# The fifth folded slab of the conditioning product moves from TensorE to VectorE, in a tile freed by the S5 states

## The chip, the cores and the metric

One Trainium2 chip, 8 NeuronCores. Every core runs the same program on its own window of the sequence, with nothing exchanged between them. The metric is the device time of one launch in microseconds, that is the time of the slowest core.

A core has five engines that run side by side and meet only at semaphores: TensorE (PE, matmuls into PSUM banks), VectorE (DVE), ScalarE (ACT), GpSimd (POOL) and SyncE (SP), which here does nothing but issue the loads of the weights. Each engine works its instructions off in program order.

## The reference

One layer of a hybrid decoder trunk on x [1, 512, 1024], conditioned on one vector c. What matters here is where the conditioning enters and what the three mixers need:

```
def adaln(c, w, b):
    m = silu(c) @ w + b              # [1, 1024] @ [1024, 3072]
    shift, scale, gate = split(m, 3)

shift, scale, gate = adaln(c, mix_mod_w, mix_mod_b)
h = rmsnorm(x, mix_pre_g) * (1 + scale) + shift
y = token_mixing(h, ...)     # sparse attention (top-k), S5 state space, gated linear attention (GLA)
x = x + gate * rmsnorm(y, mix_post_g)
shift, scale, gate = adaln(c, ffn_mod_w, ffn_mod_b)
h = rmsnorm(x, ffn_pre_g) * (1 + scale) + shift
x = x + gate * rmsnorm(conv_ffn(h, ...), ffn_post_g)
```

All of `silu(c) @ w` is known from the start, since c does not depend on x. The first two thirds of the mixer's product are wanted at once. The other eight slabs of 512 columns ("folded slabs" f0 to f7: shift and scale of the FFN in f0 to f3, the mixer's gate in f4 and f5, the FFN's gate in f6 and f7) are wanted much later, and the kernel works them off in between.

## The kernel before, in words

**Tiles and stages.** A core computes 64 tokens of its own, with all 512 tokens of its window for keys, values and states. Weights come from HBM as panels of [128, 2048] floats (1024 KB each), in 96 loads. The stages on TensorE, in order: norm and first conditioning, projection u (S5 input), the indexer, k, the S5 states, v, the S5 output (in two parts) around the own tokens' q, then gkq (GLA's keys and queries), gv (GLA's values), gr, the attention with the GLA and the gates gl0 to gl2 as fillers, the three branches, the output projection, and the FFN. The large projections run as three products of split numbers (`PARTS`): ScalarE writes the high part of a panel (`top(p)`, [128, 2048]), and VectorE or, from gkq on, GpSimd writes the low part (`low_part`, four pieces of 512 columns, TensorE waits for each).

**The loads.** SP walks the list `EARLY`: for each panel it waits until the place it goes to is free (`panel_free` of the panel before it in that place), then issues the load. Behind `EARLY` come the 59 panels of `LATE` (from gl0 on). The list is strictly in order: a wait of one panel holds all those behind it. Around the change it reads v+1, f3, f3+1, f4, f4+1, q, q+1, gkq, gkq+1, gv, f5, f5+1, gr+1, gv+1, f6, f6+1, gr. Places 0 to 3 are the four of the ring; before, f1 to f6 use places 1 and 2, q places 0 and 1, gkq places 2 and 3.

**A folded slab on TensorE** (`rows_of`, `gemv_panel`): two panels, four matmuls each, with four column groups at once, into the PSUM bank `slow`; ScalarE copies the 512 partial rows (`rows_copy`), and TensorE adds them up across partitions with a vector of ones (`folded`), which ScalarE copies to its place. f3 and f4 go between the token tiles of v (`in_v`): f3 in the first half, f4 in the second.

**A folded slab on VectorE** (`row_sums_of`, for those in `BY_VECTOR`): eight passes over [128, 512], one TENSOR_SCALAR and seven SCALAR_TENSOR_TENSOR, weight times a column of c plus the sum so far; TensorE then only does `folded`. Before, f5 and f6 are done so: f5 behind the log-sigmoid of the GLA gates, f6 behind the cumulative sums.

**VectorE around the change:** scan and states of the S5 layer, ending in two copies of `xst` to `xpair` (these signal `state_ready`); 16 rounds of top-k (`topk`); the mask (`mask_ready`); then GLA gates, f5, cumulative sums (`keep` is their multiplier, written by GpSimd), f6, GLA products, attention.

**The tile r1** (4160 columns) holds `zst` in columns 0 to 2047 and `xst` from 2048, until `state_ready`; later `gv` (0 to 2047), `ktok` and `tail`.

Of the kernel before, what the change touches and what calls it, by code (L numbers as in the profile page):

```python
# [26 lines left out]
BW = 512  # L27
# [9 lines left out]
NC = T // GC  # L37
# [41 lines left out]
def panels_of(*names):  # L79
# [7 lines left out]
         [PAN["gv"], PAN["f5"], PAN["f5"] + 1, PAN["gr"] + 1, PAN["gv"] + 1, PAN["f6"], PAN["f6"] + 1, PAN["gr"]])  # L87
EARLY_SLOTS = {PAN[name] + i: s[i] for names, s in ((("f1", "f2", "f3", "f4", "f5", "f6"), (1, 2)), (("gkq",), (2, 3)),
                                                    (("q",), (0, 1)), (("k", "v", "gv"), (0, 3)), (("u",), (12, 3)),
# [53 lines left out]
FOLDS, GROUPS, GW = 8, 4, 32  # L143
BY_VECTOR = (5, 6)
VECTOR_PANELS = [PAN[f"f{i}"] + half for i in BY_VECTOR for half in range(2)]
# [49 lines left out]
def build_program(nc):  # L195
# [19 lines left out]
    with ctx:  # L215
# [198 lines left out]

        def row_sums(i):
            return r_ph[:, BW * ((i + 1) % 2):BW * ((i + 1) % 2) + BW]

# [6 lines left out]
        def panel_at(p):  # L424

            region, first = next((r, f) for r, f in ((r3, 14), (r2, 12), (ring, 0)) if slot(p) >= f)
            return region[:, PW * (slot(p) - first):PW * (slot(p) - first) + PW]
# [95 lines left out]
        @block.sync  # L523
        def _(sp):
            for tt in range(NT):
                sp.dma_start(xtok[:, tt], x[P * tt:P * tt + P, :]).then_inc(x_in[tt], 16)
            for p in EARLY:
                if BEFORE[p] is not None:
                    panel_free(sp, BEFORE[p])
                elif p == PAN["gr"] + 1:  # L530
                    side_read(sp, SIDE["y"])
                sp.dma_start(panel_at(p), panels[p]).then_inc(panel_in[slot(p)], 16)
            for n, load in enumerate(LATE):
                at = LATE_AT[n]
                if LATE_BEFORE[n] is not None:
                    late_free(sp, LATE[LATE_BEFORE[n]])
                elif at < RING:
                    panel_free(sp, SLOT_PANELS[at][-1])
                elif at in BEHIND_TOKENS:
                    sp.wait_ge(acc_done, ACC["gv"] + NT)  # L540
                else:
                    sp.wait_ge(acc_done, ACC["o"] + 2 if at in BEHIND_MIXERS else ACC["oT"] + 1)
                src = late_source(load)
                dst = late_at(load)
                if len(src.shape) == 3:
                    dst = dst.rearrange("p (c n) -> p c n", c=2)
                sp.dma_start(dst, src).then_inc(panel_in[at], 16)
            sp.wait_ge(y_out_ready, 1)
            for c in range(2):
                sp.dma_start(out[:, BW * c:BW * c + BW], y_out[OWN * c:OWN * c + OWN, :]).then_inc(out_st, 16)  # L550
            sp.wait_ge(out_st, 32)
# [3 lines left out]
        def _(pool):  # L555
# [70 lines left out]
            for d in range(2):  # L626
                pool.tensor_copy(u_pair[:, :, d, d, :], ub[:, :, NM - NMO:NM].rearrange("p (g d) m -> p g d m", d=2)[:, :, d]
                                 ).then_inc(upair_ready, 1)
            for p in LOW_BY_POOL:
                low_part(pool, p, low_pool)  # L630


            side_copied(pool, SIDE["yT"])
            pool.memset(r3[:, 2048:2560], 0.0).then_inc(g_zero, 1)
            st.do(pool.memset(keep, 1.0))
            st.settle()
            pool.memset(keep.rearrange("p (c t) -> p c t", c=NC)[:, :, 0:1], 0.0).then_inc(g_zero, 1)
            for j in range(L):
# [28 lines left out]
        def _(act):  # L667
# [139 lines left out]
            for tt in range(NT):  # L807
                acc_copy(ACC["v"] + tt, v_sb[:, tt])
                if tt == 0:
                    folded(3)  # L810
            rows_copy(4)
            top(PAN["gkq"])
            act.wait_ge(toep_in, 16 * L)
            acc_copy(ACC["q"], qtok[:, :])
            folded(4)
            act.wait_ge(state_ready, 2)
# [18 lines left out]
            top(PAN["gv"] + 1)  # L835
            act.wait_ge(valid_here, 48)
            for tt in range(NT):
                acc_copy(ACC["gv"] + tt, gv[:, tt], scale=vcol[:, tt:tt + 1])
                if tt == 0:
                    folded(5)  # L840
# [168 lines left out]
        def _(dve):  # L1009
# [301 lines left out]
            def row_sums_of(i):  # L1311

                if i == BY_VECTOR[0]:
                    side_read(dve, SIDE["y"])
                elif i >= BY_VECTOR[0] + 2:
                    fold_done(dve, i - 2)
                for half in range(2):
# [16 lines left out]


            for a in range(2):
                n = SIDE["z"] + a
                side_read(dve, n)
                dve.wait_ge(f_abs, a + 1)
                ts(cum[:, a], side(n)[:, :], col("gate_b", a), 0.0, ALU.add, ALU.min).then_inc(side_out[n % 3], 1)  # L1340
# [4 lines left out]
            st.settle()  # L1345
            row_sums_of(5)
            dve.wait_ge(g_zero, 2)
# [202 lines left out]
        def _(pe):  # L1550
# [333 lines left out]
            def in_v(half, tt):  # L1884
                if tt == 0:
                    if half:
                        folded(3)
                    else:
                        states(1)
                elif tt % 2:  # L1890
                    rows_of(3 + half, tt // 2)

# [3 lines left out]
            tokens(ACC["q"], PAN["q"], h_own, NK, BW, every, True)  # L1896
            folded(4)
            s5_output((2, 3))
# [29 lines left out]
            def in_gv(half, tt):  # L1928
                if tt == 0 and half:
                    folded(5)  # L1930

            token_slab("gv", in_gv)
# [291 lines left out]
```

## Time and profile before

| what | us |
|---|---|
| time, median of 3 runs | 411.97 (411.35 to 413.17) |
| the profiled execution's own time | 412.43 |
| its span on the slowest core (core 7) | 410.7 |
| spans of all cores | 406.5 to 410.7 |
| TensorE busy | 383.5 (93%) |
| VectorE busy | 225.4 (55%) |
| ScalarE busy | 155.9 (38%) |
| GpSimd busy | 65.5 (16%) |

The rows below are all of core 7. The profiled execution's time is 1.7 us over its span and 0.46 us over the median of the runs. Start times count from the first instruction. In a timeline row, "[5.34 <-DMA ring<-panels]" says that the engine was idle for 5.34 us before it and that a load ended that. The program's names `r1`, `r2`, `r3` all read "r" in the profile, and every matmul written through the helper `mm` has line L1552, every copy of ScalarE line L671. A matmul on 32-bit floats appears as two records.

### The profile page before, as it was taken

The numbers are of one execution on the slowest core, as the hardware profiler recorded it, in microseconds if no ns is written. First come the engines' busy times: TensorE is split into PE (matmuls) and PEld (weight loads), VectorE is DVE, ScalarE is ACT, GpSimd is POOL, SyncE is SP. The second block draws the span as 40 slices with busy tenths as digits, with TensorE's granted clock in tenths as the row PEclk, the third lists the DMA queues.
The fourth block names the chain that finished last, engine by engine and source line by source line (L and its number), as shares of the span: only waits on it lengthen the run. The fifth ranks groups of instructions, "written<-read, shape, count | busy, mean of one in ns | idle before, by whom it ended". The sixth has DMA issues, their size and how long they took to land.

```text
span 410.7 us, 6831 instructions; the slowest of 8 cores (406.5 to 410.7 us)
## 1 busy us (share of the span) xinstructions
PE 383.5 (93%) x2722; PEld 219.7 (53%) x2722; DVE 225.4 (55%) x584; ACT 155.9 (38%) x291; POOL 65.5 (16%) x94
## 2 busy tenths in 40 slices
PE   0898999999989999998999999999999999999994
PEld 0665676677667675875633553555335333344531
DVE  1579599999999999929903301032222303333731
ACT  4733254532430114471246524653123215433630
POOL 1100324104007014738300000000500000000000
PEclk9899999999989999999999999999999999999999
DMA  8999997209874959352899999999999999999971
GB/s 219 326 325 326 331 337 227 105 2 183 226 227 159 309 179 336 135 211 102 247 270 327 340 341 332 338 309 340 322 338 336 304 330 335 340 341 322 299 283 26
DMA packets 21599, 109.66 MB, mean 267 GB/s; under 512 B 2336, under 2 KB 2480, under 8 KB 13888
## 3 DMA queue, kind: packets, MB, share of 16 engines
q1 hardware_dynamic: 19168, 103.03, 76.2%
q0 software_dynamic: 2256, 6.05, 6.4%
q8 instruction: 21, 0.34, 0.3%
q10 hardware_dynamic: 144, 0.15, 0.1%
q14 instruction: 10, 0.08, 0.1%
HBM read 106.47 MB, written 1.57 MB: 263 GB/s over the span
## 4 chain that ended last, share of the span: by engine, by line
PE 63%; DVE 22%; DMA 5%; ACT 5%; issue 3%; SPq 0%; DVEq 0%; ACTq 0%
PE bank L1552 59%; DVE r_ph L1325 3%; DMA ring<-panels 3%; DMA r<-x 2%; DVE r_tmp L1014 1%; PE bank L2121 1%; DVE r_tmp L1017 1%; DVE r_tmp L1015 1%; DVE r_tmp L1016 1%; DVE r_tmp L1164 1%; DVE work L1195 1%; DVE r L1169 1%; PE bank L1680 1%; DVE r_kv L1137 1%; ACT r_tmp L919 1%
## 5 line engine op out<-in xcount | busy, mean ns | idle before, releaser
L1527 DVE SCALAR_TENSOR_TENSOR r_tmp<-r_u,cols_sb,r_tmp 128x64 f32<-128x64 f32 x88 | 20.8, 281 | 28.8 <-ACT r_tmp L982 27.2
L1552 PE MATMUL bank<-h_hi_r,highs_r 128*128 128x512 f32 x80 | 32.5, 406 | 1.5 <-ACT h_hi_r L671 1.5
L1552 PE MATMUL bank<-ring,r_s 128*32 128x256 f32 (+2 forms) x192 | 30.9, 472 | 1.3 <-DMA ring<-panels 1.3
L1552 PE MATMUL bank<-h_lo_r,highs_r 128*128 128x512 f32 x80 | 31.5, 394 | 0.2
L1552 PE MATMUL bank<-r,r_kv 128*32 128x256 f32 (+2 forms) x256 | 31.1, 449 | 0.6 <-ACT r_kv L671 0.6
L1552 PE MATMUL bank<-highs_r,h_hi_r 128*128 128x512 f32 (+1 forms) x72 | 28.9, 401 | 0.9 <-POOL ring_r L517 0.7
L1552 PE MATMUL bank<-highs_r,h_lo_r 128*128 128x512 f32 (+1 forms) x72 | 28.0, 389 | 0.0
L1552 PE MATMUL bank<-ring_r,h_hi_r 128*128 128x512 f32 (+1 forms) x72 | 27.8, 386 | 0.0
L517 POOL TENSOR_TENSOR ring_r<-ring,highs_r 128x512 fp32r<-128x512 f32 x16 | 22.4, 1430 | 22.6 <-ACT highs_r L671 22.6
L1552 PE MATMUL bank<-h_hi_r,ring_r 128*128 128x512 f32 x64 | 25.1, 392 | 0.2 <-DVE ring_r L1147 0.2
L671 ACT ACTIVATE r_ph<-bank 128x512 f32<-128x512 f32 (+2 forms) x21 | 10.8, 520 | 30.9 <-PE bank L1552 28.3
L1552 PEld LDWEIGHTS bank<-r,r_kv 128*32 128x32 f32 (+2 forms) x256 | 13.2, 123 | 17.4 <-issue 13.6
L1552 PE MATMUL bank<-r_kv,r_ph 128*128 128x64 f32 (+2 forms) x96 | 21.9, 387 | 0.4 <-ACT r_ph L671 0.4
L671 ACT ACTIVATE highs_r<-ring 128x2048 fp32r<-128x2048 f32 (+1 forms) x12 | 17.8, 1482 | 9.6 <-DMA ring<-panels 9.6
L1552 PEld LDWEIGHTS bank<-ring,r_s 128*32 128x32 f32 (+2 forms) x192 | 11.4, 127 | 18.6 <-issue 15.0
L1552 PEld LDWEIGHTS bank<-h_hi_r,highs_r 128*128 128x128 f32 x80 | 15.0, 188 | 9.5 <-issue 6.7
L1552 PE MATMUL bank<-ring,r_kv 128*32 128x256 f32 (+1 forms) x168 | 19.9, 455 | 0.0
L671 ACT ACTIVATE r_kv<-bank 128x512 f32<-128x512 f32 (+1 forms) x16 | 9.2, 581 | 26.5 <-PE bank L1552 25.6
L1552 PEld LDWEIGHTS bank<-highs_r,h_hi_r 128*128 128x128 f32 x72 | 14.0, 194 | 7.6 <-issue 3.4
L1435 DVE CUSTOM_DVE_ANT_0 r_tmp<-bank,mb 128x512 f32<-128x512 f32 x8 | 5.4, 687 | 22.0 <-PE bank L1552 22.0
L1552 PEld LDWEIGHTS bank<-h_lo_r,highs_r 128*128 128x128 f32 x80 | 15.0, 188 | 4.1 <-DVE h_lo_r L1150 0.8
L1552 PEld LDWEIGHTS bank<-r_kv,r_ph 128*128 128x128 f32 (+2 forms) x96 | 12.8, 189 | 7.6 <-issue 5.9
(362 smaller groups left out, 730.4 us busy)
## 6 DMA issues: line engine op xcount, KB each, us to landing
ring<-panels SPq DMA_DIRECT2D x48, 1024.0 KB, 13.4
r<-panels SPq DMA_DIRECT2D x24, 1024.0 KB, 23.8
h_hi<-panels SPq DMA_DIRECT2D x8, 1024.0 KB, 23.3
h_lo<-panels SPq DMA_DIRECT2D x8, 1024.0 KB, 23.5
highs<-panels SPq DMA_DIRECT2D x8, 1024.0 KB, 24.3
r<-x SPq DMA_DIRECT2D x4, 512.0 KB, 9.0
u_dram<-r_u POOLq DMA_DIRECT2D x1, 1024.0 KB, 5.0
r_u<-u_dram POOLq DMA_DIRECT2D x8, 128.0 KB, 8.6
```

Of the source, the lines that this page charges most:

```text
L517: eng.tensor_tensor(low_at(p)[:, cut], panel_at(p)[:, cut], high_at(p)[:, cut].bitcast(F32), ALU.subtract).then_inc(signal, 1)
L671: act.activation(dst, src, ACT.Copy, scale=scale).then_inc(signal, 1)
L919: act.activation((junk, junk_h)[i], src, ACT.Square, accum_out=stat[:, first + i:first + i + 1]).then_inc(y_sq, 1)
L1014: st.do(tt_(t[0], ar, br, ALU.mult))
L1015: st.do(tt_(t[1], ai, bi, ALU.mult))
L1016: st.do(tt_(t[2], ar, bi, ALU.mult))
L1017: st.do(tt_(t[3], ai, br, ALU.mult))
L1137: ts(hT[:, k], hT[:, k], pre[:, k:k + 1], mod[:, k:k + 1], ALU.mult, ALU.add).then_inc(h_whole, 1)
L1325: ins = stt(row_sums(i), w, c, row_sums(i), ALU.mult, ALU.add)
L1435: dve.tensor_tensor_reduce(logit[:, i % 2], side(n)[:, :], mb, -(DH ** -0.5), 3.0e38, ALU.add, ALU.min, amax[:, i:i + 1]).then_inc(side_ou ...
L1527: stt(cb[:, j % 2, r, q], uT[:, j % 2, r, q, 2 - back:2 - back + OWN], col("conv_w", (2 - back) * 2 * NF + ch), cb[:, j % 2, r, q], ALU.mu ...
L1552: ins = pe.matmul(dst, w, moving, start=start, stop=stop, **kw)
```

## The change

- `BY_VECTOR` becomes (4, 5, 6): f4 is summed by VectorE too, into columns 1536 to 2047 of `r_tmp`. TensorE loses the eight matmuls of f4 in v, ScalarE the copy of its rows.
- f4's two panels get places 10 and 11, which are the two halves of `r1`. SP waits for `state_ready` before it loads the first of them.
- TensorE's `folded(4)` moves from behind q to the end of gv's first half; ScalarE's copy of it moves ahead of its copies of gv, and ScalarE waits there for VectorE to be through with both panels of f4 (gv overwrites the first).
- VectorE sums f4 and f5 right behind the mask, ahead of the GLA gates; f6 stays where it was. Its wait for the fold two slabs back is gone.
- GpSimd writes the GLA's zeros and `keep` ahead of its last low part, not behind it.

```diff
@@ EARLY_SLOTS
-EARLY_SLOTS = {... ((("f1", "f2", "f3", "f4", "f5", "f6"), (1, 2)), (("gkq",), (2, 3)),
+EARLY_SLOTS = {... ((("f1", "f2", "f3", "f5", "f6"), (1, 2)), (("f4",), (10, 11)), (("gkq",), (2, 3)),
...
-BY_VECTOR = (5, 6)
+BY_VECTOR = (4, 5, 6)
...
         def row_sums(i):
+            if i == BY_VECTOR[0]:
+                return r_tmp[:, 3 * BW:4 * BW]
             return r_ph[:, BW * ((i + 1) % 2):BW * ((i + 1) % 2) + BW]
...
         def panel_at(p):
-            region, first = next((r, f) for r, f in ((r3, 14), (r2, 12), (ring, 0)) if slot(p) >= f)
+            region, first = next((r, f) for r, f in ((r3, 14), (r2, 12), (r1, 10), (ring, 0)) if slot(p) >= f)
...
@@ sync
                 elif p == PAN["gr"] + 1:
                     side_read(sp, SIDE["y"])
+                elif p == PAN["f4"]:
+                    sp.wait_ge(state_ready, 2)
                 sp.dma_start(panel_at(p), panels[p]).then_inc(panel_in[slot(p)], 16)
@@ gpsimd
             for p in LOW_BY_POOL:
+                if p == LOW_BY_POOL[-1]:
+                    side_read(pool, SIDE["y"])
+                    pool.memset(r3[:, 2048:2560], 0.0).then_inc(g_zero, 1)
+                    st.do(pool.memset(keep, 1.0))
+                    st.settle()
+                    pool.memset(keep.rearrange("p (c t) -> p c t", c=NC)[:, :, 0:1], 0.0).then_inc(g_zero, 1)
                 low_part(pool, p, low_pool)
             side_copied(pool, SIDE["yT"])
-            pool.memset(r3[:, 2048:2560], 0.0).then_inc(g_zero, 1)
-            st.do(pool.memset(keep, 1.0))
-            st.settle()
-            pool.memset(keep.rearrange("p (c t) -> p c t", c=NC)[:, :, 0:1], 0.0).then_inc(g_zero, 1)
@@ scalar
-            rows_copy(4)
             top(PAN["gkq"])
             act.wait_ge(toep_in, 16 * L)
             acc_copy(ACC["q"], qtok[:, :])
-            folded(4)
...
             top(PAN["gv"] + 1)
             act.wait_ge(valid_here, 48)
+            folded(4)
+            act.wait_ge(vector_used, 2)
@@ vector
             def row_sums_of(i):
-                if i == BY_VECTOR[0]:
+                if i == BY_VECTOR[1]:
                     side_read(dve, SIDE["y"])
-                elif i >= BY_VECTOR[0] + 2:
-                    fold_done(dve, i - 2)
...
+            row_sums_of(4)
+            row_sums_of(5)
             for a in range(2):
                 n = SIDE["z"] + a
...
             st.settle()
-            row_sums_of(5)
             dve.wait_ge(g_zero, 2)
@@ tensor
-                elif tt % 2:
-                    rows_of(3 + half, tt // 2)
+                elif tt % 2 and not half:
+                    rows_of(3, tt // 2)
...
             tokens(ACC["q"], PAN["q"], h_own, NK, BW, every, True)
-            folded(4)
             s5_output((2, 3))
...
             def in_gv(half, tt):
-                if tt == 0 and half:
+                if half and tt == 0:
                     folded(5)
+                elif tt == 3 and not half:
+                    folded(4)
```

SP's queue before, from the load of f2+1 on (row 14 is v+1; row 15 holds f3, f3+1, f4, f4+1; row 16 is q, row 17 q+1 and gkq, row 18 gkq+1, row 19 gv):

```order
13 L532 DMA ring<-panels 128x2048 [waits gemv_used]
14 L532 DMA ring<-panels 128x2048 [waits acc_done]
15 L532 DMA ring<-panels 128x2048 [waits gemv_used] x4
16 L532 DMA ring<-panels 128x2048 [waits front_used]
17 L532 DMA ring<-panels 128x2048 [waits gemv_used] x2
18 L532 DMA ring<-panels 128x2048 [waits acc_done]
19 L532 DMA ring<-panels 128x2048 [waits front_used]
```

The same stretch of SP's queue now (row 15 holds f3, f3+1; rows 16 and 17 are f4 and f4+1, into `r1`; row 18 is q, row 19 q+1 and gkq, row 20 gkq+1, row 21 gv):

```order
15 L537 DMA ring<-panels 128x2048 [waits gemv_used] x2
16 L537 DMA r<-panels 128x2048 [waits state_ready]
17 L537 DMA r<-panels 128x2048
18 L537 DMA ring<-panels 128x2048 [waits front_used]
19 L537 DMA ring<-panels 128x2048 [waits gemv_used] x2
20 L537 DMA ring<-panels 128x2048 [waits acc_done]
21 L537 DMA ring<-panels 128x2048 [waits front_used]
```

The load of f4 has left the places that TensorE frees and waits for VectorE's states; q, q+1, gkq, gkq+1 and gv stand behind that wait.

TensorE before, from the end of v to the turn of q (row 337 is f4's second panel, 338 to 341 and 344 to 347 the S5 output, 342 q, 343 `folded(4)`):

```order
336 L1552 MATMUL bank<-highs_r,h_lo_r 128x512
337 L1552 MATMUL bank<-ring,cpad 32x512 x4
338 L1552 MATMUL bank<-r,r_tmp 32x128 x8
339 L1552 MATMUL bank<-r,r_ph 32x128 x8
340 L1552 MATMUL bank<-r,r_tmp 32x128 x8
341 L1552 MATMUL bank<-r,r_ph 32x128 x8
342 L1552 MATMUL bank<-ring,r_s 128x512 x8
343 L1552 MATMUL bank<-gemv,ones 1x512
344 L1552 MATMUL bank<-r,r_tmp 32x128 x8
```

TensorE now, the same stretch:

```order
335 L1558 MATMUL bank<-highs_r,h_lo_r 128x512
336 L1558 MATMUL bank<-r,r_tmp 32x128 x8
337 L1558 MATMUL bank<-r,r_ph 32x128 x8
338 L1558 MATMUL bank<-r,r_tmp 32x128 x8
339 L1558 MATMUL bank<-r,r_ph 32x128 x8
340 L1558 MATMUL bank<-ring,r_s 128x512 x8
341 L1558 MATMUL bank<-r,r_tmp 32x128 x8
```

f4's matmuls are gone from v, and its fold from behind q; the fold stands at row 469 now, behind the first half of gv.

VectorE before, from the last top-k round on (343 to 346 the mask, 347 and 348 the GLA gates, 349 and 350 f5, 351 the scans, 355 and 356 f6):

```order
346 L1309 TENSOR_SCALAR mb<-mb 128x512
347 L1340 TENSOR_SCALAR r<-bank,cols_sb 128x512 x2
348 L1344 TENSOR_TENSOR r<-r 128x1024
349 L1323 TENSOR_SCALAR r_ph<-ring,cpad 128x512
350 L1325 SCALAR_TENSOR_TENSOR r_ph<-ring,cpad,r_ph 128x512 x7
351 L1349 SCALAR_TENSOR_TENSOR r<-r 128x512 x2
```

VectorE now:

```order
346 L1316 TENSOR_SCALAR mb<-mb 128x512
347 L1328 TENSOR_SCALAR r_tmp<-r,cpad 128x512
348 L1330 SCALAR_TENSOR_TENSOR r_tmp<-r,cpad,r_tmp 128x512 x7
349 L1328 TENSOR_SCALAR r_ph<-ring,cpad 128x512
350 L1330 SCALAR_TENSOR_TENSOR r_ph<-ring,cpad,r_ph 128x512 x7
351 L1347 TENSOR_SCALAR r<-bank,cols_sb 128x512 x2
352 L1351 TENSOR_TENSOR r<-r 128x1024
353 L1355 SCALAR_TENSOR_TENSOR r<-r 128x512 x2
```

f4 and f5 stand between the mask and the GLA gates.

## Rows read from the trace of the kernel before

**Rows 1.** Page: GB/s moved in 40 equal slices of the span.

```profile
GB/s 219 326 325 326 331 337 227 105 2 183 226 227 159 309 179 336 135 211 102 247 270 327 340 341 332 338 309 340 322 338 336 304 330 335 340 341 322 299 283 26
```

**Rows 2.** Chain that ended last, 117 to 220: start us, us, piece.

```profile
118.82 43.00 PE bank L1552 x345
...
186.74 1.67 DVE r_ph L1325
...
205.70 11.15 DMA ring<-panels
```

**Rows 3.** TensorE's timeline, end of v to gkq+1: start us, us, engine, line, operation.

```profile
149.24 1.06 PE L1552 MATMUL bank<-ring,cpad 128*32 128x512 f32 x8
150.13 0.62 PE L1552 MATMUL bank<-r,r_tmp 128*32 128x128 f32 x16
...
151.99 7.13 PE L1552 MATMUL bank<-ring,r_s 128*128 128x512 f32 x16
...
162.16 0.47 PE L1552 MATMUL bank<-h_hi_r,highs_r 128*128 128x512 f32 x1
...
169.16 0.60 PE L1673 MATMUL bank<-ident,r_tmp 128*128 128x128 f32 x4
```

**Rows 4.** VectorE's timeline: last copies of the states; the mask.

```profile
145.10 0.88 DVE L1283 COPY r_ph<-r 64x512 f32<-64x512 f32 x2
...
172.86 1.40 DVE L1309 TENSOR_SCALAR mb<-mb 128x512 f32<-128x512 f32 x1
```

**Rows 5.** SP's timeline: issues of f4, f4+1, q, q+1; the first late loads.

```profile
129.42 14.62 SPq L532 DMA_DIRECT2D ring<-panels  x4
...
202.55 4.04 SPq L547 DMA_DIRECT2D ring<-panels  x3
```

**Rows 6.** DMA issues, 150.0 to 150.6 (gkq): count, KB each, us to landing.

```profile
ring<-panels SPq DMA_DIRECT2D x1, 1024.0 KB, 5.9
```

**Rows 7.** DMA issues, 136.0 to 136.3 (f4+1).

```profile
ring<-panels SPq DMA_DIRECT2D x1, 1024.0 KB, 7.3
```

**Rows 8.** DMA issues, 190 to 191 (f6).

```profile
ring<-panels SPq DMA_DIRECT2D x1, 1024.0 KB, 4.9
```

**Rows 9.** DMA issues, 371 to 373 (the last panel, issued at 371.89).

```profile
ring<-panels SPq DMA_DIRECT2D x1, 1024.0 KB, 28.4
```

**Rows 10.** ScalarE's timeline: high part of gkq.

```profile
156.31 1.91 ACT L671 ACTIVATE highs_r<-ring 128x2048 fp32r<-128x2048 f32 x1 [5.34 <-DMA ring<-panels]
```

**Rows 11.** GpSimd's timeline: low parts of gkq and of gv+1.

```profile
158.31 5.00 POOL L517 TENSOR_TENSOR ring_r<-ring,highs_r 128x512 fp32r<-128x512 f32 x4 [10.39 <-ACT highs_r L671]
...
186.19 6.73 POOL L517 TENSOR_TENSOR ring_r<-ring,highs_r 128x512 fp32r<-128x512 f32 x4 [8.30 <-ACT highs_r L671]
```

**Rows 12.** VectorE's timeline: seven of the eight passes of f6.

```profile
200.20 5.47 DVE L1325 SCALAR_TENSOR_TENSOR r_ph<-ring,cpad,r_ph 128x512 f32<-128x512 f32 x7
```

**Rows 13.** TensorE's timeline: gv's second half, gr, gl0, the last panel.

```profile
190.83 0.39 PE L1552 MATMUL bank<-highs_r,h_lo_r 128*128 128x512 f32 x1
...
195.20 1.02 PE L1552 MATMUL bank<-r_ph,ones 128*1 128x512 f32 x2 [1.25 <-DVE r_ph L1325]
196.14 0.50 PE L1552 MATMUL bank<-highs_r,h_hi_r 128*128 128x512 f32 x1
...
205.16 3.67 PE L1552 MATMUL bank<-ring,r_s 128*128 128x512 f32 x8 [0.54 <-DMA ring<-panels]
...
216.90 3.80 PE L1552 MATMUL bank<-ring,r_s 128*64 128x512 f32 x40 [0.76 <-DMA ring<-panels]
...
403.02 1.89 PE L1552 MATMUL bank<-ring,r_u 128*64 128x512 f32 x8
```

**Rows 14.** By stretch: PE, PEld, DVE, ACT, POOL busy, clock, DMA share, GB/s.

```profile
119.25:122.66 3.41, 3.41 (x10) 2.64 (x9) 3.17 (x6) 1.91 (x1) 0.00 (x0) 0.50 0.99 252
116.40:117.70 1.30, 0.00 (x1) 0.00 (x1) 1.30 (x2) 1.09 (x2) 0.00 (x0) 1.00 0.99 365
...
300.00:400.00 100.00, 98.84 (x833) 41.45 (x833) 32.12 (x125) 37.74 (x102) 0.00 (x0) 1.00 0.98 323
```

More of the change, by code:

```diff
@@ L87 @@
          [PAN["gv"], PAN["f5"], PAN["f5"] + 1, PAN["gr"] + 1, PAN["gv"] + 1, PAN["f6"], PAN["f6"] + 1, PAN["gr"]])
-EARLY_SLOTS = {PAN[name] + i: s[i] for names, s in ((("f1", "f2", "f3", "f4", "f5", "f6"), (1, 2)), (("gkq",), (2, 3)),
+EARLY_SLOTS = {PAN[name] + i: s[i] for names, s in ((("f1", "f2", "f3", "f5", "f6"), (1, 2)), (("f4",), (10, 11)), (("gkq",), (2, 3)),
                                                     (("q",), (0, 1)), (("k", "v", "gv"), (0, 3)), (("u",), (12, 3)),
```

## The prediction, made before the changed kernel ran

> **What bounds the kernel now.** I read the table of busy time first: TensorE is busy for 383.5 of 410.7 us, every other engine far less, so a microsecond taken from TensorE is worth one unless something else then ends last. The chain of waits says where that holds. From 118.82 on it is TensorE for 43 us; at 186.74 it is in VectorE's sum of f5; and at 205.70, when VectorE has left f6's second panel, it goes over to the load of gl0's second panel, which takes its place and holds TensorE until 216.9 [rows 2]. Behind that, TensorE is 98.8 of 100 us busy between 300 and 400 [rows 14], although DMA is nearly full too, at 299 to 341 GB/s in every slice from 216 to 390 [rows 1]. So two things must be watched in any change of the middle: TensorE's stops, and when panels are asked for and land. The last panel is issued at 371.89, lands 28.4 us later at 400.3 [rows 9], and is used at 403.02 [rows 13]. The late loads are 2.7 us ahead of TensorE there: little, but ahead.
>
> **The part that I take for decisive: what stands behind the new wait in SP's queue.** Before, f4 and f4+1 wait only for TensorE to leave f3; the loads of f4, f4+1, q and q+1 are issued between 129.42 and 144.04 [rows 5], so q is there when TensorE asks for it at 151.99 [rows 3]. Now f4 waits for the states. VectorE's last copy of them ends at 145.10 + 0.88 = 145.98 [rows 4], and it gets there no earlier than before, since nothing ahead of it changes. SP works in order, so f4, f4+1, q, q+1, gkq and gkq+1 all go out at 146.0 or just behind, in this order, and q is third instead of being issued some 10 us earlier. The queue stands idle while it waits.
>
> When they land: the first panel into an idle queue takes 5.9 or 7.3 us (4.9 in the quickest case) [rows 6 to 8]; I take 6.3. Each further one costs its bytes: 1.049 MB at the 325 to 341 GB/s of a full slice [rows 1] is 3.1 to 3.2 us; I take 3.2. That gives f4 152.3, f4+1 155.5, q 158.7, q+1 161.9, gkq 165.1, gkq+1 168.3.
>
> **TensorE up to q.** It loses f4's two panels in v, 1.06 us each [rows 3], 2.1 together, and arrives at q at 149.9 instead of 151.99. There it waits for q until 158.7: 8.8 us. q's two halves of 3.6 us (7.13 in all [rows 3]) end at 165.9, the second part of the S5 output takes 1.9 like the first (150.13 to 151.99 [rows 3]), and with the turn of q TensorE stands ready for gkq at about 168.2. The 2.1 us gained, and the fold of f4 that is taken away behind q, go into this wait and are worth nothing by themselves.
>
> **gkq is later still, by its own load.** Its high part takes ScalarE 1.9 us from landing (1.91 [rows 10]), its low part GpSimd 5.0 us in four pieces [rows 11]: 165.1 + 1.9 + 5.0 = 172.0, with 0.1 for the hops 172.1. TensorE's first group takes a piece at a time and ends 0.7 us behind the last one, at 172.8. The half has 24 matmuls of 512 columns and 12 of 256, in 7.0 us (162.16 to 169.16 [rows 3]), 0.233 a matmul of 512; 18 such units are left, 4.2 us, so it ends at 177.0. Before it ended at 169.16. **Term 1: +7.8 us.** gkq+1 (landed 168.3, low part done near 177) isn't waited for, as TensorE wants its last piece near 179.
>
> **gv.** The fold of f4 now stands in gv, where nothing hides it. The fold of f5 took 196.14 - 195.20 = 0.94 [rows 13]. **Term 2: +0.9.** In exchange the stops at the head of gv's second half go: 190.83 + 0.23 to 196.14 [rows 13] is 5.1 us, of which twelve matmuls are 2.8 and the fold 0.94, so 1.4 us were waiting for GpSimd's low part and for VectorE's f5. (The row's idle time of 1.25 before the fold isn't all a wait; records of matmuls are missing there.) Now f5 is summed earlier and the low part of gv+1, which took 6.73 instead of 5.0 beside f5 [rows 11], meets shorter work. **Term 3: -1.4.**
>
> **gr and gl0.** gr's panel is asked for when gv's first half is through, near 198.6, and lands before gv ends: the 0.54 of [rows 13] goes. f6 is summed by about 205, while gr ends near 218, so gl0's first two panels are in and the 0.76 of [rows 13] goes too. **Term 4: -1.3.**
>
> **VectorE.** Sixteen passes behind the mask, which ends at 174.26 [rows 4]. A pass takes 0.78 (5.47 for seven [rows 12]) and 1.67 beside a piece of GpSimd's low part [rows 2]; some six meet one (gkq+1 and gv), so f4 and f5 take 10 + 8 = about 17.5 us and end near 192. TensorE wants f4 at 199 and f5 at 202: covered by 7 us or more. Gates, scans and tail (7.6 us) and f6 (6.0) end near 205, covered by gr until 218. ScalarE's new wait for VectorE ahead of gv's copies is over by then. Were this cover gone, each microsecond would count in full. ScalarE loses one copy of 0.6 us off the path. GpSimd's zeros cost 1.1 us in an idle time of 8.3 us before gv+1's low part [rows 11]: nothing.
>
> **Late loads.** They start in earnest when gv ends, near 211.5, with two panels already in, against 202.55 with none [rows 5]. 202.55 + 2 x 3.3 is 209.2, so their stream is 2.4 us later while TensorE is some 6 later: its lead grows, and no new wait comes of it. Nothing there gives time back either, as TensorE is 98.8% busy [rows 14].
>
> **Sum:** 7.8 + 0.9 - 1.4 - 1.3 = +6.0 us. The profiled execution of 412.43 would become 418.4; from the median of 411.97, which is 0.46 lower, **418.0 us**.
>
> **TensorE's clock**, an unknown with two bounds. Between 116.4 and 117.7 TensorE ran nothing, and 119.25 to 122.66 went at half the clock, 0.50 or 1.2 GHz [rows 14], which costs 1.7 us of work. A stop of 8.8 us may bring this back once. Nothing of it shows if it falls into the stop or into q, since gkq waits for its low part anyway and has up to 2 us of room; 1.7 us if it falls behind. I take 0. The Trainium skill, "TensorE: Matmul & The Clock Gate", Part 1, says that a TensorE that has idled is set back to 1.2 GHz and must work itself up again; it speaks against any change that makes TensorE stop here, and the trace agrees in kind (0.50 behind the stop at 116.4).
>
> **Rivals.**
> 1. *The stop is cheaper.* The first panel lands in 4.9 and the others follow at 3.1 each: gkq at 163.3 instead of 165.1, all else equal. +4.2, 416.2 us. For it: the row of f6. Against it: rows 6 and 7, and several cores draw on the memory at once.
> 2. *The stop is dearer.* 7.3 us for the first, 3.3 for the others, gkq at 166.5, and the half clock exposed: +6.0 + 1.4 + 1.7, 421.1 us. With only the clock, 419.7.
> 3. *VectorE becomes the bound.* If all sixteen passes went at 1.67, f4 and f5 would end at 201 and f6 near 215; gl0's second panel would then land after 221 and could stop TensorE for up to 3 us: 421.0. It decides once f5 ends behind 202. Against it: GpSimd's low parts cover only some 10 us of the stretch. The Trainium skill, "SBUF — State Buffer", section "SBUF: two separate sides", calls the port pair that VectorE and GpSimd share an exclusive lock, where the loser waits for the whole instruction; by that, six passes would be 0.78 + 1.25 each, 2 us more in all, still covered, and the measured 1.67 stands in its place.
> 4. *Not slower: the loads behind the wait cost nothing.* The terms other than the stop are then what counts: 2.1 of v and 0.8 of the fold gone, +0.9 - 1.4 - 1.3, together -4.7, 407.3 us. It needs q to land by 149.9, 3.9 us after the states. The break-even is term 1 at 1.8 us: gkq landed by 159.1, five panels in 13 us, 1.7 us a panel behind the first, over 600 GB/s, where no slice shows more than 341 [rows 1]. Were the order of the queue other than SP's program says, this case would hold; that is also how the change would do what it says.
>
> **How the numbers follow.** The forecast 0.66; rival 1 0.12; rival 2 0.12; rival 3 0.03; rival 4 0.07. The low end takes in rival 1 with a margin for waits that TensorE has later and that could shrink, 414.8; the high end stops at 420.8, and leaves out rival 4 and the dearest of 2 and 3. A measurement of this kernel can tell about 0.5% from no change, that is 2.1 us. Faster by more: 0.05, most of rival 4. Within: 0.05, the rest of it and the lowest of rival 1. Slower by more: 0.90.
>
> **What would show each step.** f4's load issued at 146 with q's at its heels, where q's was issued at 136; a stop of TensorE of 8 to 9 us ahead of q's matmuls, put down to a load; q at 158 to 159; gkq's high part near 165, TensorE's stops in gkq's first group put down to GpSimd; the turn behind gkq's first half at 177; f4 and f5 summed by 192 without TensorE waiting for VectorE; no wait for a load at gr and gl0; from gl0 to the end the same length as before. I am wrong if q is there in time, if later stages shrink by more than 1 us, or if VectorE is waited for.

## The result, and the profile after

The changed kernel takes **420.05 us** (median of 4 runs, the lowest 418.67), against 412.57 for the kernel before on the same chip. The ratio of undisturbed runs is 1.0164, 95% interval 1.012 to 1.0207: **1.6% slower**, 6.8 us. Forecast were 418.0 us and a range of 414.8 to 420.8. The profiled execution took 419.19. In some comparisons a group of cores ran at a lower granted clock in one or more of the runs, of the kernel before as well (here in one of the four runs of each, without which the medians are 419.19 and 411.97): medians count those runs, ratios leave them out, and where too few were left I give single undisturbed runs, or the spans of undisturbed cores, and no ratio.

The page after is that of core 0, the slowest now (before, it was core 7 with 410.7):

```profile
span 417.4 us, 6808 instructions; the slowest of 8 cores (410.6 to 417.4 us)
PE 381.4 (91%) x2706; PEld 218.5 (52%) x2706; DVE 236.0 (57%) x592; ACT 154.8 (37%) x290; POOL 65.7 (16%) x94
PEclk9999999999999966999999999999999999999999
GB/s 199 323 352 339 329 344 234 40 84 126 236 261 113 21 294 295 198 273 130 227 204 322 351 341 338 344 313 332 332 353 335 297 346 346 344 345 314 324 181 25
```

TensorE works 2 us less and ends 6.7 us later. In the fourteenth slice (136 to 146 us), where [rows 1] has 309 GB/s, the loads stand nearly still at 21: that is SP waiting for the states. SP's timeline (as in [rows 5]) shows what goes out when the wait ends, and the table of DMA issues (as in [rows 6 to 8]) how long a panel took: f4, issued at 142.7 to 143.1, then f4+1 and q, issued by 144.0:

```profile
142.89 0.80 SPq L537 DMA_DIRECT2D r<-panels  x2
143.74 33.76 SPq L537 DMA_DIRECT2D ring<-panels  x7
...
208.81 4.04 SPq L552 DMA_DIRECT2D ring<-panels  x3
```

```profile
r<-panels SPq DMA_DIRECT2D x1, 1024.0 KB, 6.7
...
r<-panels SPq DMA_DIRECT2D x1, 1024.0 KB, 10.9
ring<-panels SPq DMA_DIRECT2D x1, 1024.0 KB, 13.9
```

TensorE's timeline, from the S5 output to gv's end and on to gl0 (as in [rows 3, 13]):

```profile
145.26 0.64 PE L1558 MATMUL bank<-r,r_tmp 128*32 128x128 f32 x16 [1.01 <-POOL r_tmp L632]
...
157.80 9.96 PE L1558 MATMUL bank<-ring,r_s 128*128 128x512 f32 x16 [10.59 <-DMA ring<-panels]
167.70 0.64 PE L1558 MATMUL bank<-r,r_tmp 128*32 128x128 f32 x16
...
170.00 0.48 PE L1558 MATMUL bank<-h_hi_r,highs_r 128*128 128x512 f32 x1
...
176.97 0.60 PE L1679 MATMUL bank<-ident,r_tmp 128*128 128x128 f32 x4
...
197.62 1.02 PE L1558 MATMUL bank<-r_tmp,ones 128*1 128x512 f32 x2
...
201.52 1.02 PE L1558 MATMUL bank<-r_ph,ones 128*1 128x512 f32 x2
...
210.77 3.59 PE L1558 MATMUL bank<-ring,r_s 128*128 128x512 f32 x8
...
222.62 3.80 PE L1558 MATMUL bank<-ring,r_s 128*64 128x512 f32 x40 [0.94 <-DMA ring<-panels]
...
230.13 1.94 PE L1558 MATMUL bank<-h_hi,r_s 128*64 128x512 f32 x8 [0.81 <-DMA h_hi<-panels]
```

A stop of 10.59 us has taken the place of none. gkq's two helpers idle behind it: ScalarE's high part and GpSimd's low part (as in [rows 10, 11]) ran at

```profile
163.44 1.91 ACT L678 ACTIVATE highs_r<-ring 128x2048 fp32r<-128x2048 f32 x1 [18.55 <-DMA ring<-panels]
```

```profile
165.43 5.04 POOL L520 TENSOR_TENSOR ring_r<-ring,highs_r 128x512 fp32r<-128x512 f32 x4 [20.63 <-ACT highs_r L678]
```

VectorE's timeline (as in [rows 4, 12]) holds what I had not looked for, an idle 6.74 us in the middle of the top-k:

```profile
141.99 0.88 DVE L1290 COPY r_ph<-r 64x512 f32<-64x512 f32 x2
...
167.81 2.95 DVE L1306 TENSOR_SCALAR r_u<-r_u,cols_sb 128x128 f32<-128x128 f32 x4 [6.74 <-PE bank L1558]
...
179.85 0.43 DVE L1316 TENSOR_SCALAR mb<-mb 128x512 f32<-128x512 f32 x1
...
181.75 8.18 DVE L1330 SCALAR_TENSOR_TENSOR r_tmp<-r,cpad,r_tmp 128x512 f32<-128x512 f32 x7
...
190.36 7.30 DVE L1330 SCALAR_TENSOR_TENSOR r_ph<-ring,cpad,r_ph 128x512 f32<-128x512 f32 x7
...
206.46 5.48 DVE L1330 SCALAR_TENSOR_TENSOR r_ph<-ring,cpad,r_ph 128x512 f32<-128x512 f32 x7
```

**Where the time went.** The table gives lengths on TensorE, from the first instruction of one stage to that of the next, as means over the eight cores of a profiled execution (in e1, over the four undisturbed cores). "S5 output to gkq+1" is the stretch of the stop; gv runs to gr's first matmul; gr includes the fold of f6, and "gl0" is from there to the transposes at L1950 (L1943 before). The predicted changes were worked out on core 7.

| stretch | before | after | predicted change | measured | e1 | e2 | e4 |
|---|---|---|---|---|---|---|---|
| S5 states, v | 35.0 | 33.2 | -2.1 | -1.9 | | 33.3 | 35.0 |
| S5 output to gkq+1 | 19.2 | 29.7 | +9.9 | +10.4 | 18.2 | 22.9 | 19.2 |
| gv | 27.0 | 24.3 | -1.0 | -2.7 | 26.7 | 25.2 | 24.5 |
| gr | 7.95 | 7.91 | 0 | 0 | | 7.95 | 7.91 |
| gl0 | 6.82 | 6.65 | -0.8 | -0.2 | 7.4 | 7.2 | 6.5 |
| end, mean of cores | 408.75 | 414.06 | +6.0 | +5.3 | | 409.18 | 404.50 |

What stands behind gl0 has the same length within 0.2. Ahead of the S5 states, where no version differs, e4's profiled execution is 0.9 us shorter than that of the kernel before and those of the other columns at most 0.4, so 0.9 us of e4's earlier end isn't its own doing. The slowest core lost more than the mean, 6.7 us: spans were 406.5 to 410.7 and are 410.6 to 417.4.

### The profile page after: what moved, and what is told of

Same layout as the page of the kernel before. It is cut to its first block, busy times and chain, and to the rows that moved or that the text cites. A ratio compares the mean times of both kernels' runs of the same rounds, so it can differ in the third digit from the quotient of the medians.

```text
span 417.4 us, 6808 instructions; the slowest of 8 cores (410.6 to 417.4 us)
## 1 busy us (share of the span) xinstructions
PE 381.4 (91%) x2706; PEld 218.5 (52%) x2706; DVE 236.0 (57%) x592; ACT 154.8 (37%) x290; POOL 65.7 (16%) x94
## 4 chain that ended last, share of the span: by engine, by line
PE 41%; DMA 4%; DVE 4%; ACT 2%; issue 1%; SPq 0%; ACTq 0%
PE bank L1558 38%; DMA h_hi<-panels 4%; DVE r_ph L1330 1%; PE bank L2128 1%; ACT r_tmp L926 1%; PE bank L2023 1%; PE bank L1686 1%; DVE r L1355 1%; DVE r L1351 0%; ACT L901 0%; ACT L878 0%; DVE r L1363 0%; DVE r_kv L1484 0%; ACT r_ph L678 0%; ACT r_u L878 0%
## 5 line engine op out<-in xcount | busy, mean ns | idle before, releaser
L1558 PE MATMUL bank<-ring,r_s 128*32 128x256 f32 (+2 forms) x192 | 33.7, 488 | 11.5 <-DMA ring<-panels 11.5
L1558 PEld LDWEIGHTS bank<-ring,r_s 128*32 128x32 f32 (+2 forms) x192 | 12.5, 133 | 30.3 <-issue 26.5
L1558 PE MATMUL bank<-h_hi_r,ring_r 128*128 128x512 f32 x64 | 25.1, 392 | 0.2 <-DVE ring_r L1154 0.2
L1558 PEld LDWEIGHTS bank<-r_kv,r_ph 128*128 128x128 f32 (+2 forms) x96 | 12.8, 189 | 7.6 <-issue 5.9
L1558 PEld LDWEIGHTS bank<-highs_r,h_hi_r 128*128 128x128 f32 x72 | 13.5, 188 | 5.9 <-issue 3.4
```

Source lines behind the costliest of these rows:

```text
L1558: ins = pe.matmul(dst, w, moving, start=start, stop=stop, **kw)
```

## The experiments

Theory Q: the loss is the stop at q, and the stop is the queue's order: q stands behind two panels that wait for the states. Rivals: the clock that TensorE loses in the stop; VectorE's extra eight passes; and, for the gains, that f4's move does nothing and f5's earlier place does all.

Of the times that I expected, those of e1, e2, e8, e9 and e10 were missed, each time because the kernel was 2.5 to 3.2 us slower than the top of the range that I gave the theory; e1b and e3 missed theirs by 0.4 and 0.7 us.

The kernel before had 412.0 beside e1 to e4, about 412.5 beside e1b and e5 to e7, 412.33 beside e8 and e9, and 411.87 beside e10 and e4b.

**e1_f4_last**: the changed kernel, with f4's loads behind gkq's.

```diff
- ... panels_of("f3", "f4", "q", "gkq") +
+ ... panels_of("f3", "q", "gkq", "f4") +
```

> The changed kernel with one difference: in the list of loads f4 and f4+1 stand behind gkq+1 and no longer ahead of q. Nothing is computed in another way. Theory (the loss is what stands behind the wait for the states in SP's queue): q and gkq land as before the change, the stop of 9 to 12 us ahead of q goes, TensorE keeps its full clock there, and what remains are the 1.9 us taken out of v, the 0.8 of the fold behind q, and the stops gone from gv: 406 to 408 us, below the kernel before (412). Rival A (VectorE has become the bound by its later mask and sums): the mask ends no earlier than about 174 and 16 passes follow, so the time stays within 2 us of the changed kernel, 418 to 420.

> The same kernel as in the first run with f4 last in the list of loads, once more. Its cores on the undisturbed die spanned 403 to 411 us, with q starting at 146 to 150 and no stop ahead of it, but with two waits that replaced it: for VectorE's f5 in gv (1.2 to 1.7 us) and for gl0's panels (0.6 to 3.3 us). Theory (SP's order cost the time, and VectorE becomes the next bound): 408 to 411 us, that is below the changed kernel by 9 to 11 and hardly below the kernel before. Rival (order alone gives all back and the gain of the change too): 406 to 407.

The one undisturbed run of the first took 410.77, that of the repeat (e1b) 411.38; undisturbed cores had spans of 403.4 to 411.1 and 402.7 to 409.8. TensorE's timeline of core 2 in e1b, q and the fold of f5:

```profile
146.03 7.13 PE L1558 MATMUL bank<-ring,r_s 128*128 128x512 f32 x16
...
188.52 1.02 PE L1558 MATMUL bank<-r_ph,ones 128*1 128x512 f32 x2 [1.25 <-DVE r_ph L1330]
```

The stop is gone with the order of three names, q takes its 7.13, and 9 us come back. Theory Q stands, and the rival of VectorE's extra eight passes falls as the cause of the loss, since e1 has them too. What is left of the change is then worth about 1 us of the launch time (2.1 and 2.6 us in the mean end of the four undisturbed cores), not the 4.7 that my rival 4 had added up. f4 on VectorE costs where f5 is wanted: TensorE waits for VectorE at f5's fold, and gv takes 26.7 us (26.5 in the repeat).

**e2_f4_behind_q**: the same, with f4 between q and gkq, so that only gkq stands behind the wait.

```diff
+ ... panels_of("f3", "q", "f4", "gkq") +
```

> The changed kernel with f4 and f4+1 behind q+1 but still ahead of gkq and gkq+1. Theory (it is the load of gkq, not only that of q, that stands behind the wait): q is there in time, no stop ahead of q, but gkq is the third panel behind the wait for the states, lands near 158 to 159, and its high and low parts take 7 us more, so that TensorE ends gkq's first half near 170 to 171 against 166 to 167 where f4 is last; 410 to 412 us, 4 us above the kernel with f4 last. Rival B (only the stop ahead of q counts): equal within 1 us to the kernel with f4 last.

Measured: 414.57, ratio 1.0062 (1.003 to 1.0094). On core 1, TensorE and ScalarE:

```profile
148.40 7.13 PE L1558 MATMUL bank<-ring,r_s 128*128 128x512 f32 x16
...
160.94 0.66 PE L1686 MATMUL bank<-ident,qtok 128*128 128x128 f32 x4 [3.52 <-ACT qtok L678]
```

```profile
158.49 1.91 ACT L678 ACTIVATE highs_r<-ring 128x2048 fp32r<-128x2048 f32 x1 [11.60 <-DMA ring<-panels]
```

q isn't waited for, gkq is, and the stretch is 3.7 us longer than before. In the changed kernel, where gkq has q and q+1 ahead of it behind the wait as well, it is 10.4 us longer: 6.7 us for two places in the queue, 3.4 each. A part of the wait shows under another name. TensorE waits for the copy of q, since that copy stands behind `top(gkq)` in ScalarE's program, and that one waits 11.60 for a load. One late panel stops two engines.

**e3_busy_in_stop, e5_busy_shorter**: the changed kernel, with 60 and then 38 products of the identity with itself into q's empty bank ahead of q, overwritten by q. That is work that the reference doesn't have. It keeps TensorE busy in the stop.

```diff
             pe.wait_ge(h_kept, 1)
+            acc_free(ACC["q"])
+            in_between(acc(ACC["q"]), 60)     # 38 in e5
             tokens(ACC["q"], ...
```

> The changed kernel with 60 transposing matmuls of the identity (128x128) put into q's empty PSUM bank right ahead of q, so that TensorE works for some 7 to 8 of the 9 to 12 us for which it otherwise stands and waits for q's panel. Theory of the clock (part of the loss is that TensorE comes back from the stop at 1.2 GHz): q takes 7.1 us instead of 9.1, but gkq waits for its own low part anyway, so 1 to 2 us of the time come back: 417.5 to 419 us. Rival C (the clock costs nothing, since q's length hides behind gkq's load): same as the changed kernel within 0.5 us.

> The changed kernel with 38 transposing matmuls of the identity ahead of q. The 60 of the run before took 13.5 us and made q start 4.7 us late, but q then took 7.0 us and not 9.1. 38 take about 8.6 us, less than the stop of 9 to 12 us, so q is not held. Theory of the clock: q takes 7.0, gkq starts 2 us earlier and then waits a little for GpSimd; 1 to 2 us below the changed kernel, 418 to 419. Rival (q's length is hidden behind gkq's low part): 419.5 to 420.5.

Measured: 419.72 and 418.87, ratios 1.0182 (1.0146 to 1.0218) and 1.017 (1.0127 to 1.0214). The sixty took 13.5 us and were longer than the stop, so that q came late; e5 is the clean one. Its 418.87 lies in the range that I had given the theory of the clock, but its ratio to the kernel before is that of the changed kernel (1.017 against 1.0164), so the times show no gain, and the stretches must decide. By stretch, the changed kernel's stop and q (columns as in [rows 14]), then e5's TensorE and its waits, all of core 0:

```profile
147.00:157.70 10.70, 0.22 (x8) 0.00 (x0) 10.22 (x22) 0.00 (x0) 0.00 (x0) 0.64 1.00 289
157.80:167.70 9.90, 9.90 (x17) 3.99 (x17) 3.13 (x7) 1.91 (x1) 2.27 (x2) 0.71 0.88 290
```

```profile
146.95 8.75 PE L1558 MATMUL bank<-ident 128*128 128x128 f32 x76
...
155.54 7.12 PE L1558 MATMUL bank<-ring,r_s 128*128 128x512 f32 x16
```

```profile
PE bank L1558 <- POOL ring_r L520: 0.8, 3, 0.3
```

The clock rival falls. In the changed kernel the granted clock is 0.64 over the stop and 0.71 over q, a mixture of the 2.4 and the 1.2 GHz level behind a stop of 10.59 us, and q takes 9.96 instead of 7.13. With TensorE kept busy q takes its 7.12 again, and then gkq's first half takes 8.6 instead of 7.0, as it waits for GpSimd. Over the eight cores the stretch from the S5 output to gkq+1 is 29.7 us in both: the 2 to 3 us of clock were hidden under gkq's load. (gv took 25.1 us in e5's profile against 24.3, most of it in a wait for GpSimd's low part, up to 0.99 us; it lies behind the stretch.)

**e4_f5_only** and its repeat: the kernel before, with f5 alone summed behind the mask, and with GpSimd's zeros ahead of its last low part. f4 stays on TensorE.

```diff
+            row_sums_of(5)
             for a in range(2):
                 n = SIDE["z"] + a
...
             st.settle()
-            row_sums_of(5)
             dve.wait_ge(g_zero, 2)
```

> The kernel before with one part of the change alone: VectorE sums f5 right behind the mask, and GpSimd writes the zeros and the multiplier ahead of its last low part; f4 stays on TensorE and in its old places. Theory: the three stops in gv's second half (for GpSimd's low part and for VectorE's f5) and part of the wait for gl0's panel go, since f5 is summed by 182 to 184, 2.5 to 4 us in all: 408 to 409.5 us. Rival D (the stops in gv are only missing records of matmuls, worth 1.4 us at most): 410 to 411 us.

> The kernel before with f5 alone moved right behind the mask, once more, for a comparison on one chip with the run beside it. 409.1 in its first run: 408.5 to 409.5 expected. If the run with f4 on VectorE and the order mended is not below it, f4 on VectorE is worth nothing beyond f5's place.

Measured: 409.11 and 409.07, ratios 0.9916 (0.9884 to 0.9949) and 0.9939 (0.991 to 0.9969). On core 1 f5 is through at 180.82, and TensorE's fold of it doesn't wait:

```profile
174.46 6.36 DVE L1327 SCALAR_TENSOR_TENSOR r_ph<-ring,cpad,r_ph 128x512 f32<-128x512 f32 x7
```

```profile
189.26 0.50 PE L1554 MATMUL bank<-highs_r,h_hi_r 128*128 128x512 f32 x1 [0.28 <-POOL ring_r L517]
...
190.50 0.50 PE L1554 MATMUL bank<-highs_r,h_hi_r 128*128 128x512 f32 x1 [0.27 <-POOL ring_r L517]
...
191.39 1.02 PE L1554 MATMUL bank<-r_ph,ones 128*1 128x512 f32 x2
```

So this part of the change alone makes the kernel faster, by 2.5 to 3.5 us. From the S5 states to the end the mean of the cores is 3.3 us shorter (3.1 in the repeat), and most of that lies in gv: 24.5 us against 27.0 (25.1 in the repeat). What f5's place and what GpSimd's zeros do of it was not taken apart.

**e6_folds_later**: e1, with the fold of f5 three token tiles later in gv (ScalarE's copy of it moves along), and the late panels taking places 3, 4, ... first.

```diff
-                if half and tt == 0:
+                if half and tt == 3:
                     folded(5)
...
-FIRST_PLACES = (1, 2, 3, 4, 5, 6, 7, 8, 9, 0)
+FIRST_PLACES = (3, 4, 5, 6, 7, 8, 9, 0, 1, 2)
```

> The kernel with f4 last in the list of loads, and two more differences: TensorE folds f5 at the end of gv's second half instead of behind its first token tile, and the first late panels (gl0, gl1) go to places 3 to 9 and 0, which TensorE frees at the end of gv and gr, and no longer to 1 and 2, which VectorE frees with f6. Theory (with the order mended, VectorE's sums are the next bound, at f5's fold and at gl0's load): both waits go, and the 1.8 us taken from TensorE come through on top of what f5's earlier sum gives (409.1): 405.5 to 408 us. Rival: the late stream of loads, which starts at gv's end instead of ahead of it, holds TensorE in the gates or at the end: 409 to 412 us.

Only spans can be given, 404.3 to 408.1. The wait for f5 is gone, and gr's panel is late in its place, here on core 4:

```profile
201.37 5.37 PE L1558 MATMUL bank<-ring,r_s 128*128 128x512 f32 x8 [3.01 <-DMA ring<-panels]
```

Its place is free near 185, but its load stands in SP's list behind f6+1, which waits for VectorE to leave f5, and went out at 190.73. It is the case of q once more.

**e8_gr_ahead**: e6, with gr's last panel ahead of f6's two.

```diff
-  ... PAN["gv"] + 1, PAN["f6"], PAN["f6"] + 1, PAN["gr"]])
+  ... PAN["gv"] + 1, PAN["gr"], PAN["f6"], PAN["f6"] + 1])
```

> The kernel with f4 last, the late fold of f5 and the late panels' other places, and one more difference: the load of gr's first panel stands ahead of f6's two. In the run without this TensorE waited 1.5 to 3.0 us for gr's panel, whose place was free 6 us before its load went out, since f6's second panel ahead of it waited for VectorE. Theory (it is again SP's order): that wait goes, and on cores whose clock is not disturbed the spans are 402 to 405 us, time 404 to 407. Rival (the panel comes late for want of bandwidth): spans as before, 404 to 408.

Measured: 409.52, ratio 0.9936 (0.9912 to 0.9959). gr starts without a wait, and the next one comes up, at gl0; core 6, the slowest:

```profile
198.79 3.70 PE L1558 MATMUL bank<-ring,r_s 128*128 128x512 f32 x8
...
212.66 3.47 PE L1558 MATMUL bank<-h_hi,r_s 128*64 128x512 f32 x8 [2.86 <-DMA h_hi<-panels]
```

f4 is off TensorE here, which saves 1.9 us in v, and gl0 takes 8.3 us instead of e4's 6.5: most of the saving is waited away. From the S5 states to the end the mean of the cores is 292.4 us, e4's 292.7, but the longest is 295.4 against 293.5.

**e10_places_back**: e8, with the late panels' places as before.

```diff
-FIRST_PLACES = (3, 4, 5, 6, 7, 8, 9, 0, 1, 2)
+FIRST_PLACES = (1, 2, 3, 4, 5, 6, 7, 8, 9, 0)
```

> The kernel with f4 last, the late fold of f5 and gr's panel ahead of f6, but with the first late panels back in places 1 to 3 as in the changed kernel. With them in places 3 and up TensorE waited for a gl0 panel on five cores (up to 2.9 us idle, 2 to 4.5 us in the stage). Theory (the late stream must start ahead of gv's end, one panel at a time as f6 is summed, and not as a burst at gv's end): the stage from the first scores to the GLA products is back at 6.5 us on most cores, 405 to 408 us. Rival (f6 is summed too late for that in this kernel, the waits stay): 409 to 410.

Measured: 411.23, ratio 0.9985 (0.9958 to 1.0013), gl0 8.8 us. The waits at gl0 don't come from the order of the places.

**e9_f5_and_order**: e4, with gr ahead of f6 and the places of e6.

> The kernel before with f5 summed behind the mask (409.1 in its run), and with the two changes of the loads alone: gr's first panel ahead of f6's two, and the first late panels in places 3 to 9 and 0. f4 stays on TensorE. Theory (TensorE has no waits left for these to remove in the gv and gr of this kernel, 0.3 to 0.5 us in all): within 1 us of 409. If f4 on VectorE is worth anything with the order mended, the run with f4 last must be below this one by up to 1.8 us.

Two undisturbed runs took 412.55 and 412.94, with gl0 at 8.8 us. With f4 on TensorE the new order of loads has nothing to cure, and TensorE waits for gl0's panels: 3 us worse than e4. Which of the two changes of the loads does it isn't shown.

**e7_topk_not_held**: the changed kernel, with VectorE's read of q behind the last four rounds of the top-k, so that the mask doesn't wait for q.

```diff
+            topk(12, TOPK // 8)
             acc_read(dve, ACC["q"])
...
-            topk(12, TOPK // 8)
```

> The changed kernel with VectorE's wait for q, which stands between the 12th and the 13th round of the top-k, moved behind the 16th together with the four products it guards. In the changed kernel VectorE stands there for 6.7 us, the mask ends at 180.3 instead of 174, and f6 is summed at 212 instead of 205. Theory (this is covered by TensorE's own delay but for gl0's panels, which are asked for 7 us later): the mask ends near 174 to 175, the sums of f4 and f5 end by 192, gl0's waits of 0.8 to 1.7 us go on the cores that have them, 419 to 420 us, 0 to 1 us below the changed kernel. Rival (VectorE's late sums are a large part of the 7 us lost): 415 us or less.

Spans are 410.2 to 418.4, those of the changed kernel 410.6 to 417.4. VectorE on core 2:

```profile
170.83 1.39 DVE L1316 TENSOR_SCALAR mb<-mb 128x512 f32<-128x512 f32 x1
...
173.70 9.18 DVE L1330 SCALAR_TENSOR_TENSOR r_tmp<-r,cpad,r_tmp 128x512 f32<-128x512 f32 x7
...
183.31 5.48 DVE L1330 SCALAR_TENSOR_TENSOR r_ph<-ring,cpad,r_ph 128x512 f32<-128x512 f32 x7
```

The mask ends at 172.2 there (180.3 on core 0 of the changed kernel), the sums at 188.8 (197.7), and gl0 takes 6.51 us on all six undisturbed cores. From the S5 output to the transposes at L1950 it is 79.2 us against 78.0 all the same, in the mean. No gain shows; whether there is a small one stays open.

## Why the prediction was right, and where it wasn't

Direction, cause and size of the main term were as forecast, and 420.05 lies 2 us above the forecast and 0.75 inside the range's end. Step by step:

- **The queue.** Right. f4 went out when the states were done, with q, q+1, gkq and gkq+1 at its heels, and e1 takes the whole loss back by the order alone. VectorE was done at 142.87 on core 0 (145.98 forecast from core 7), which moves stop and TensorE together.
- **Landings.** Forecast, from the first issue on: f4 at 6.3, q at 12.7, gkq at 19.1. On core 0 it was 6.7, 14.9 (157.80 - 142.89) and 20.5 (163.44 - 142.89), so q was sized 2.2 and gkq 1.4 too small. On core 1 f4 took 4.8 and q about 12.4 (154.71 against an issue near 142.3). What I had as one number is two, one for each core of a pair (see the end).
- **The stop**, forecast 8.8: 10.6 on core 0, 8.1 on core 1, 9.2 in the mean. **q**, forecast 7.1: 9.1 in the mean. **gkq's** low part started 2.0 behind the landing and took 5.0, as forecast.
- **Term 1**, forecast +7.8 at gkq's end: -1.9 + 10.4 = +8.5 in the mean. Taking the clock at 0 was right although the clock did fall: it fell over q, where I had said that it would be swallowed, and e5 shows that it was. The Trainium skill, "TensorE: Matmul & The Clock Gate", Part 1, has TensorE start again at 1.2 GHz after idling, and the 0.71 over q agrees. Counted as time lost, the slower q would have added 2 us that e5 doesn't find.
- **Term 2**, the fold in gv: 192.34 - 191.39 in e4 is 0.95, as forecast.
- **Term 3** is the step that failed. I took 1.4 us of stops from the rows between 190.83 and 196.14, by counting twelve matmuls there, and laid the 1.25 idle us at f5's fold largely to missing records. No record is missing. The trace has all 96 matmuls of gv, and of the twelve ahead of the fold six ran before 191.06; only these six are left (core 7 of the kernel before):

```profile
191.30 0.50 PE L1552 MATMUL bank<-highs_r,h_hi_r 128*128 128x512 f32 x1
...
192.98 0.50 PE L1552 MATMUL bank<-highs_r,h_hi_r 128*128 128x512 f32 x1 [0.72 <-POOL ring_r L517]
...
193.55 0.40 PE L1552 MATMUL bank<-highs_r,h_lo_r 128*128 128x512 f32 x1
```

  Six matmuls take 1.4 us and not 2.8, so the stops of that stretch were 2.8 us, and the 1.25 was a real wait for VectorE. The whole of gv says the same: 96 matmuls of 0.2275 are 21.8 us; before, it took 27.0 with one fold, so 4.2 us were stops (on core 7 gr's 0.54 among them); after, 24.3 with two folds, so 0.5. The stops that went are 3.7 us where terms 3 and 4 had 1.9. e4 confirms it from the other side: f5 and GpSimd's zeros earlier and nothing else, 2.5 us less in gv.
- **Term 4**: gr's wait went, as forecast. Within gl0 seven of the eight cores have no wait left, but before only two of them had one (cores 5 and 7), so there was 0.3 us to win in the mean and not the 0.76 of core 7. Core 0 now waits where it did not (0.94 and 0.81). "Two panels already in" was wrong: the first late load went out at 208.81 and the next at 211.96, as VectorE left f6's panels. Core 0's chain of waits goes over from VectorE's f6 to these loads:

```profile
211.96 0.38 SPq L552
...
212.90 17.19 DMA h_hi<-panels
```

- **VectorE.** The sixteen passes took 17.5 us (180.19 to 197.66), as forecast, but began late: f4 and f5 ended at 197.7 and f6 at 211.9, where I had 192 and 205. I had followed what the sums need and not what the top-k needs: `acc_read(dve, ACC["q"])` at L1306 sits between rounds 12 and 13, so that the stop at q stops VectorE as well, for 6.74 us. The cover of 7 us or more at f5's fold shrank to 201.5 - 197.7 = 3.8, and held. At f6 it did not on core 0.
- **The sum.** Means of the cores: -1.9 + 10.4 - 2.7 - 0.2 - 0.2 = +5.4. Against the forecast of +6.0, the stretch up to gkq+1 came out 0.7 dearer, gv 1.7 cheaper and gl0 0.6 dearer, so the near hit owes something to misses of both signs, and that part is luck. One of my own signs of being wrong came true: a later stage, gv, shrank by more than 1 us; my terms 2 to 4 had taken 1.8 off the later stages themselves, so the sign was set badly as well. The slowest core lost 6.7 where the mean lost 5.3, and I had no term for the unevenness: on core 0 the stretch of the stop is 2.0 us over the mean of the cores, and what comes from gl0 on is 1.9 over it.

## What to carry to other kernels

When a load gets a later condition, price what stands behind it in its queue before what the change saves: here q and gkq behind the wait cost 10.4 us, the work taken off TensorE in v was worth 1.9, and the order of three names in a list decided between 420 and 411. Then ask of every engine what it reads from the stage that is now late (the top-k's read of q, ScalarE's `top(gkq)` ahead of the copy of q). Before an idle time is laid to missing records, count the records of the whole stage. Take the parts of a change apart: the earlier places of f5 and of GpSimd's zeros alone give 409.1 us, the best version here together with e8 (409.5), and with f4 on VectorE as well no version was faster.

## What the runs showed of the hardware that I had not expected

Panels that all cores ask for at the same point of the program land unevenly within a pair of cores. With f4 at the head of the burst, one core of each pair (0 and 1, 2 and 3, 4 and 5, 6 and 7) had f4 4.7 to 4.9 us after its issue and q, third, 10.2 to 11.8 us after its own; the other had them after 6.3 to 6.9 and 12.8 to 14.0. These are the profiles of the changed kernel, of e5 and of e7; e2 shows the same split for f4. In all sixteen pairs of these four profiles the core that was served quicker had also issued f4 earlier, by 0.4 to 3.5 us, each counted from its own first instruction; in e3, where cores 6 and 7 issued it 0.2 us apart, both waited 5.5 us. Core 1 of the changed kernel, f4's issue and TensorE at q:

```profile
r<-panels SPq DMA_DIRECT2D x1, 1024.0 KB, 4.8
```

```profile
154.71 5.60 PE L1558 MATMUL bank<-ring,r_s 128*128 128x512 f32 x7 [8.14 <-DMA ring<-panels]
```

Core 0 waits 10.59 for the same panel. The spread of the cores' ends grew from 4.2 to 6.8 us, and the time is that of the slowest. The Trainium skill, "Trainium Architecture — The Big Picture", section "The hierarchy (trn2)", says that the cores 0 and 1, 2 and 3, and so on share one HBM stack each. The pairs agree with that. That the core which asks first is served first is the reading that fits all these pairs; no run set the order of asking, so it isn't shown.
